# Suffix sums of the log decays: a prefix scan on VectorE and transposes, in place of products with triangular matrices

## The chip, the cores and the metric

One Trainium2 chip, 8 cores, each running the same program on its own part of the sequence; the cores do not exchange data. The time is the device time of the slowest core, in microseconds. PE is TensorE, DVE is VectorE, ACT is ScalarE, POOL is GpSimd, SP is SyncE, whose queue issues the DMAs.

## The reference

One layer of a hybrid block: sliding-window attention and gated linear attention (GLA) side by side, an output projection, and a SwiGLU FFN. The change touches only the decays of the GLA part. Cut to that:

```python
hn = rms_norm(h, norm1_w[l]); proj = hn @ w_in[l]          # h: 48 pads, 16 meta tokens, 2048 frames of 1024
gate_logit = (glr @ gla_gate_w2[l] + gla_gate_b[l])        # rank 16 -> 4 heads x 64 key features
log_a = log_sigmoid(gate_logit) / 16                       # per token and key feature; 0 where not valid
# per chunk of 64 tokens:
cum = cumsum(log_a, axis=2); total = cum[:, :, -1]
kdec = kc * exp(total - cum)                               # keys times the decay that follows them in the chunk
U = einsum('bncht,bnchv->bnhtv', kdec, vc); G = exp(total)
S = G * S + U                                              # scan over chunks
o = einsum('bncht,bnhtv->bnchv', qc, S_all)
```

Everything is float32.

## The kernel before, in words

Each core owns two tiles of 128 tokens (OWN = 2). It does not receive the GLA state of the cores ahead of it: it computes the keys and decays of all earlier tokens itself, 14 earlier tiles (PRE) in 7 groups of two (GROUPS), nearest first, and one edge tile (EDGE, with the meta tokens). The state at the start of its own part is the sum over all earlier tokens of key times decay-to-the-end times x, turned into values afterwards with the gv weights. So every earlier token needs the sum of the log decays of all tokens between it and the core's own part: a suffix sum over the sequence, per key feature.

All matmuls of float32 data run as three passes of fp32r operands (three_pass, L329): high part by low part, low by high, high by high. ScalarE makes the high parts, VectorE the low parts. The order of work on every engine is written out by hand in the five engine blocks; semaphores (wait_ge, then_inc) tie them.

The stages in time: the loads of the first weights and the q and kvg projections (to 44 us); the attention over the own tiles, interleaved with the key projections of tiles 0 to 7 (to 88 us); the loop over the groups of earlier tiles (88 to 180 us); the state, the output projection and the FFN (to the end).

In the group loop (L1338 on PE, L1509 on ACT, L1679 on DVE), round g does this on PE: prefix_sum of the group's two tiles (keys times x, 24 products of 512 columns, with the logits of group g+2 between), the key projection of one tile (keys_of, 24 products of 272 columns), decay_sums(g+1), the key projection of another tile, decay_carry(g+1), and rank_transpose. The decay work of a group is:

- logits (L532): gate logits with tokens on the partitions, features in the columns; gates (L542): abs, exp, ln on ACT; log_decay (L554): min(logit, 0) minus that, on DVE, into gb.
- la_split_hi on ACT (L588) and la_split_lo on DVE (L595): high and low parts, times vld, which is 0 for tokens that are not there.
- decay_sums (L603): products of the triangular matrix `later` and the all-ones matrix with both parts, added into the PSUM bank B_DECAY, which holds the running sums. decay_exp (L616) on ACT takes the exponential into gb. decay_carry (L623) adds `rest` and `ones` products, so that the bank holds the group's full sum for the next group.
- key_decay (L642) on DVE multiplies the keys kk by gb; key_hi on ACT and key_lo on DVE split the product for prefix_sum.

The own tiles do the same per chunk of 64 with `tri` (own_decays, L566, fp32 without a split), and the edge tile with edge_decay (L633).

ACT also computes the sum of squares of every tile (squares, L386, rows of line L391), from x_in, a pair of buffers that the DMA queue refills (load_x, L369) once DVE has split the x that it held (split_x_lo, L437, rows of line L439). On ACT squares(tile_no(g + 2, 1)) stands directly ahead of decay_exp(g + 1) (L1523, L1524). GpSimd turns the sums into the norm's scale.

Of the kernel before, what the change touches and what calls it, by code (L numbers as in the profile page):

```python
# [5 lines left out]
F32 = mybir.dt.float32  # L6
F32R = mybir.dt.float32r
# [38 lines left out]
C_ID, C_TRI, C_CHUNK, CONSTS = 0, P, 2 * P, 2 * P + 2  # L46

S_LATER, S_REST, S_ONES, S_ROW, S_MASK, S_W2 = 0, P, 2 * P, 3 * P, 3 * P + CH, 3 * P + CH + WIN
# [56 lines left out]
def build(nc, x, xt, w, n1w, n2w, fw, gw, sinks, consts, setup, valid, out):  # L105
    with ExitStack() as mem:
# [8 lines left out]
        ident, tri = cst[:, C_ID:C_ID + P], cst[:, C_TRI:C_TRI + P]  # L115
        carry = alloc("carry", [P, 3 * P], F32R)
        later, rest, ones = (carry[:, i:i + P] for i in (S_LATER, S_REST, S_ONES))
# [6 lines left out]
        vld = alloc("vld", [P, TILES])  # L124
# [38 lines left out]
        la_edge = alloc("la_edge", [P, GK])  # L163
        kk = alloc("kk", [P, 2, 2 * GK])
        la_hi = alloc("la_hi", [P, 2 * GK], F32R)
        la_lo = alloc("la_lo", [P, 2 * GK], F32R)
# [62 lines left out]
        gate_act, la_ready, edge_la = sem("gate_act"), sem("la_ready"), sem("edge_la")  # L229
        own_decay, own_exp, own_kdec = sem("own_decay"), sem("own_exp"), sem("own_kdec")  # L230
        la_hi_ready, la_lo_ready = sem("la_hi_ready"), sem("la_lo_ready")
        decay_ready, dec_out, carried = sem("decay_ready"), sem("dec_out"), sem("carried")
# [237 lines left out]

        def key_out(dve, n):
# [17 lines left out]
            if n > EDGE and n >= 4:  # L489

                dve.wait_ge(rank_ready, 1 if n - 4 < EDGE else (n - 4 - EDGE - 1) // 2 + 2)
# [14 lines left out]

        def rank_transpose(pe, c):
            tiles = chain_tiles(c)
            pe.wait_ge(kg_out, tiles[-1] + 1)
            if c == 0:  # L510
                pe.wait_ge(k_out, 1)
            else:
                pe.wait_ge(la_ready, c)
            if c == 1:
                pe.wait_ge(own_exp, 2)
# [16 lines left out]
        def logits(pe, c):  # L532

            pe.wait_ge(rank_lo, c + 1)
            if c == 0:
                pe.wait_ge(setup_done, 1)
            for j in range(len(chain_tiles(c))):
                ins = nc.tensor.matmul(bank[:, B_LOGIT, j * GK:(j + 1) * GK], rank_t[:, j * P:(j + 1) * P], w2[:],  # L538
                                       start=True, stop=True)
            ins.then_inc(logit_ready, 1)  # L540

        def gates(act, c):  # L542

            cols = slice(0, len(chain_tiles(c)) * GK)
            act.wait_ge(logit_ready, c + 1)
            if c > 0:
                act.wait_ge(la_ready, c)
# [6 lines left out]
        def log_decay(dve, c):  # L554

            cols = slice(0, len(chain_tiles(c)) * GK)
            dst = la_edge if c == LAST_CHAIN else gb
            dve.wait_ge(gate_act, 3 * c + 3)
            nc.vector.scalar_tensor_tensor(out=dst[:, cols], in0=bank[:, B_LOGIT, cols], scalar=0.0, in1=ga[:, cols],
                                           op0=ALU.min, op1=ALU.subtract).then_inc(la_ready, 1)  # L560
            if c == LAST_CHAIN:
                dve.wait_ge(la_ready, c + 1)
                nc.vector.tensor_scalar(la_edge[:], la_edge[:], vld[:, EDGE:EDGE + 1], None, ALU.mult).then_inc(edge_la, 1)


# [1288 lines left out]
```

## Time and profile before

| | us |
|---|---|
| median of 3 timed runs | 423.1 (422.45 to 424.31) |
| profiled execution, span of its slowest core (core 0) | 425.1 |
| spans of all 8 cores | 416.1 to 425.1 |
| PE busy, core 0 | 406.2 (96%) |
| DVE busy, ACT busy, POOL busy | 253.4 (60%), 222.5 (52%), 25.2 (6%) |
| mean granted PE clock, core 0 | 0.979 of full |

For the profiled execution there is no other time than its span. A busy PE is counted from the start of an instruction to its modelled end, and neighbours overlap; the chain of the work that ended last shows the time between them. The group loop is where PE is busy throughout, and DVE and ACT wait in turns.

### The profile page before, as it was taken

Reading aid. Unit: us, or ns where it says so; the run is one execution under the profiler, and the core shown is the slowest. Engines: PE = TensorE matmul, PEld = TensorE weight load, DVE = VectorE, ACT = ScalarE, POOL = GpSimd, SP = SyncE. Lnnn points to the kernel's source line nnn. Section 1 sums busy time; section 2 is a strip of 40 time slices with the busy share of each in tenths; the row PEclk is TensorE's granted clock in tenths of the full one; section 3 lists DMA queues with packets and bytes.
Section 4 is the critical chain, followed back from the end, with each engine's and each line's share of the span. In section 5 each row is a group of like instructions: output and inputs, shape, how many; then the busy total and the mean of one; then the engine's idle time right before and its main releaser. Section 6 shows DMA issues by size and latency. Waiting matters only on the chain.

```text
span 425.1 us, 5959 instructions; the slowest of 8 cores (416.1 to 425.1 us)
## 1 busy us (share of the span) xinstructions
PE 406.2 (96%) x2299; PEld 343.4 (81%) x2299; DVE 253.4 (60%) x368; ACT 222.5 (52%) x347; POOL 25.2 (6%) x48
## 2 busy tenths in 40 slices
PE   5987899999989999999999999999999999999993
PEld 2876888889979988878888888888888888888982
DVE  3554668667867875565886757446445445545515
ACT  3565356667587763665545455434434433534403
POOL 0010001002111220020010000000000000000001
PEclk8899799999999999999999999999999999999998
DMA  6997902426545624042545677556555566555302
GB/s 149 283 299 178 338 10 100 150 100 197 146 152 200 195 75 176 16 166 81 164 124 186 167 240 223 173 195 202 176 187 191 187 198 194 161 199 194 94 0 99
DMA packets 20906, 69.77 MB, mean 164 GB/s; under 512 B 2704, under 2 KB 2960, under 8 KB 20880
## 3 DMA queue, kind: packets, MB, share of 16 engines
q1 hardware_dynamic: 20880, 69.41, 52.0%
q8 instruction: 18, 0.29, 0.3%
q14 instruction: 8, 0.07, 0.0%
HBM read 68.35 MB, written 1.05 MB: 163 GB/s over the span
## 4 chain that ended last, share of the span: by engine, by line
PE 84%; DMA 9%; DVE 2%; ACT 2%; issue 1%; SPq 0%; POOLq 0%; POOL 0%; DVEq 0%; ACTq 0%
PE bank L331 25%; PE bank L333 24%; PE bank L332 24%; DMA stage<-in_w 7%; DMA x_in<-in_x 1%; PE bank L1148 1%; PE bank L766 1%; DVE w_lo L325 1%; PE bank L764 1%; ACT w_hi L310 1%; PE bank L609 1%; PE bank L627 1%; PE bank L696 1%; PE bank L538 0%; PE bank L1095 0%
## 5 line engine op out<-in xcount | busy, mean ns | idle before, releaser
L323 DVE TENSOR_TENSOR w_lo<-stage,w_hi 128x1024 fp32r<-128x1024 f32 x48 | 58.8, 1224 | 49.5 <-ACT w_hi L308 49.3
L308 ACT ACTIVATE w_hi<-stage 128x1024 fp32r<-128x1024 f32 x48 | 51.0, 1062 | 62.6 <-PE bank L333 53.7
L331 PE MATMUL bank<-w_hi,xo_lo 128*128 128x512 f32 (+1 forms) x192 | 72.9, 380 | 4.5 <-DVE w_lo L325 4.5
L333 PE MATMUL bank<-w_hi,xo_hi 128*128 128x512 f32 (+1 forms) x192 | 71.6, 373 | 0.0
L332 PE MATMUL bank<-w_lo,xo_hi 128*128 128x512 f32 (+1 forms) x192 | 71.5, 372 | 0.0
L323 DVE TENSOR_TENSOR wkg_lo<-stage,wkg_hi 128x1024 fp32r<-128x1024 f32 x26 | 32.7, 1256 | 30.1 <-ACT wkg_hi L308 30.1
L331 PEld LDWEIGHTS bank<-w_hi,xo_lo 128*128 128x128 f32 x192 | 36.8, 192 | 12.5 <-issue 4.2
L333 PEld LDWEIGHTS bank<-w_hi,xo_hi 128*128 128x128 f32 x192 | 36.8, 191 | 6.4
L332 PEld LDWEIGHTS bank<-w_lo,xo_hi 128*128 128x128 f32 x192 | 36.9, 192 | 6.0
L308 ACT ACTIVATE wkg_hi<-stage 128x1024 fp32r<-128x1024 f32 x26 | 27.6, 1060 | 26.7 <-PE bank L333 24.0
L331 PE MATMUL bank<-wkg_hi,xo_lo 128*128 128x512 f32 (+1 forms) x96 | 36.7, 382 | 4.4 <-ACT q_sb L809 4.4
L331 PE MATMUL bank<-wkg_hi,xt_lo 128*128 128x272 f32 (+1 forms) x128 | 39.2, 306 | 0.0
L332 PE MATMUL bank<-wkg_lo,xt_hi 128*128 128x272 f32 (+1 forms) x128 | 38.6, 302 | 0.0
L333 PE MATMUL bank<-wkg_hi,xt_hi 128*128 128x272 f32 (+1 forms) x128 | 38.6, 302 | 0.0
L333 PE MATMUL bank<-wkg_hi,xo_hi 128*128 128x512 f32 (+1 forms) x96 | 35.9, 374 | 0.0
L332 PE MATMUL bank<-wkg_lo,xo_hi 128*128 128x512 f32 (+1 forms) x96 | 35.9, 374 | 0.0
L331 PE MATMUL bank<-w_hi,xt_lo 128*128 128x512 f32 (+1 forms) x88 | 32.7, 372 | 0.0
L333 PE MATMUL bank<-w_hi,xt_hi 128*128 128x512 f32 (+1 forms) x88 | 32.6, 370 | 0.0
L332 PE MATMUL bank<-w_lo,xt_hi 128*128 128x512 f32 (+1 forms) x88 | 32.5, 370 | 0.0
L325 DVE SCALAR_TENSOR_TENSOR w_lo<-stage,n,w_hi 128x512 fp32r<-128x512 f32 x32 | 22.6, 749 | 15.2 <-ACT w_hi L310 15.0
L310 ACT ACTIVATE w_hi<-stage,n 128x512 fp32r<-128x512 f32 x32 | 21.4, 715 | 9.8 <-DMA stage<-in_w 8.7
L331 PEld LDWEIGHTS bank<-wkg_hi,xt_lo 128*128 128x128 f32 x128 | 24.1, 188 | 1.6 <-issue 0.6
(202 smaller groups left out, 740.1 us busy)
## 6 DMA issues: line engine op xcount, KB each, us to landing
stage<-in_w SPq DMA_DIRECT2D x87, 512.0 KB, 4.5
x_in<-in_x SPq DMA_DIRECT2D x16, 512.0 KB, 4.3
xt_in<-in_xt SPq DMA_DIRECT2D x15, 512.0 KB, 4.9
stage<-in_w SPq DMA_DIRECT2D x6, 256.0 KB, 8.0
xt_in<-in_xt SPq DMA_DIRECT2D x4, 256.0 KB, 7.3
x_own<-in_x SPq DMA_DIRECT2D x2, 512.0 KB, 9.4
out<-x_own SPq DMA_DIRECT2D x4, 256.0 KB, 2.4
stage<-in_w SPq DMA_DIRECT2D x2, 408.0 KB, 6.1
```

Of the source, the lines that this page charges most:

```text
L308: ins = nc.scalar.activation(hi, stage[n % STAGE][:, c], ACT.Copy)
L310: ins = nc.scalar.activation(hi, stage[n % STAGE][:, c], ACT.Copy, scale=n1[:, k:k + 1])
L323: ins = nc.vector.tensor_tensor(lo, stage[n % STAGE][:, c], hi.bitcast(F32), ALU.subtract)
L325: ins = nc.vector.scalar_tensor_tensor(out=lo, in0=stage[n % STAGE][:, c], scalar=n1[:, k:k + 1], in1=hi.bitcast(F32), op0=ALU.mult, op1=A ...
L331: nc.tensor.matmul(o, a_l, b_h, start=first, stop=False)
L332: nc.tensor.matmul(o, a_h, b_l, start=False, stop=False)
L333: return nc.tensor.matmul(o, a_h, b_h, start=False, stop=last)
L609: nc.tensor.matmul(bank[:, B_DECAY, :], later, la[:], start=g == 0 and i == 0, stop=False, skip_group_check=True)
L627: nc.tensor.matmul(bank[:, B_DECAY, :], rest, la[:], start=False, stop=False, skip_group_check=True)
L696: ins = nc.tensor.matmul(o, q_sb[r, 2 * hs_ + j, c * CH:(c + 1) * CH], windows[r, c * PREV:c * PREV + WIN], start=c != 0, stop=True)
L764: ins = nc.tensor.matmul(o, pt_own[:, head, q], values[0:CH, c + 1, v], start=False, stop=True)
L766: nc.tensor.matmul(o, pt_prev[:, head, q], values[:, c, v], start=True, stop=False)
```

## The change

The log decays are now computed with features on the partitions and tokens in the columns, so that a sum over tokens runs along a row. The logits product swaps its operands (w2 stationary, rank_t moving). gates makes two arrays: gr = relu(-logit) and ga = ln(1 + exp(-|logit|)); their sum is minus the log decay, before the 1/16. decay_cum on DVE runs tensor_tensor_scan over both, 256 tokens for each half of the features, started from the previous group's last sum; decay_exp takes exp of minus a sixteenth of it; decay_transposes on PE turns the result back to tokens on partitions, and key_decay reads it from PSUM. The earlier tiles and the meta tokens are laid out in reverse order by the host, so that a prefix sum is the suffix sum. A missing token gets a logit of 1e30 through one more row of the stacked rank operand (mask_row, a copy of one column on GpSimd for each tile), in place of the multiplication by vld. la_hi, la_lo, the triangular matrices and their loads (384 columns of setup, 130 of consts) go. decay_sums, decay_carry and edge_decay go.

```diff
         def gates(act, c):
...
-            nc.scalar.activation(ga[:, cols], bank[:, B_LOGIT, cols], ACT.Abs).then_inc(gate_act, 1)
-            act.wait_ge(gate_act, 3 * c + 1)
-            nc.scalar.activation(ga[:, cols], ga[:, cols], ACT.Exp, scale=-1.0).then_inc(gate_act, 1)
-            act.wait_ge(gate_act, 3 * c + 2)
-            nc.scalar.activation(ga[:, cols], ga[:, cols], ACT.Ln, bias=1.0).then_inc(gate_act, 1)
+            nc.scalar.activation(a, logit, ACT.Abs).then_inc(gate_act, 1)
+            nc.scalar.activation(r, logit, ACT.Relu, scale=-1.0).then_inc(gate_act, 1)
+            act.wait_ge(gate_act, GATE_STEPS * c + 1)
+            nc.scalar.activation(a, a, ACT.Exp, scale=-1.0).then_inc(gate_act, 1)
+            act.wait_ge(gate_act, GATE_STEPS * c + 3)
+            nc.scalar.activation(a, a, ACT.Ln, bias=1.0).then_inc(gate_act, 1)
...
+        def own_sums(dve):
+            dve.wait_ge(gate_act, GATE_STEPS)
+            for p in range(2):
+                for c in range(CHUNKS):
+                    v = slice(p * 2 * P + c * CH, p * 2 * P + (c + 1) * CH)
+                    ins = nc.vector.tensor_tensor_scan(cum[:, 1, p, c * CH:(c + 1) * CH], gr[:, v], ga[:, v], 0.0,
+                                                       ALU.add, ALU.add)
+            ins.then_inc(cum_ready, 1)
+            dve.wait_ge(cum_ready, 1)
+            sums = cum[:, 1, :, 0:2 * P].rearrange("q p (c n) -> q p c n", n=CH)
+            nc.vector.tensor_tensor(gb[:].rearrange("q (p c n) -> q p c n", p=2, n=CH),
+                                    sums[:, :, :, CH - 1:CH].to_broadcast([P, 2, CHUNKS, CH]), sums,
+                                    ALU.subtract).then_inc(own_rest, 1)
...
+        def decay_cum(dve, g):
+            b, n = g % 2, group_cols(g)
+            dve.wait_ge(gate_act, GATE_STEPS * (g + 1) + GATE_STEPS)
...
+                nc.vector.tensor_copy(cum[:, b, :, 0:1], cum[:, 1 - b, :, 2 * P:2 * P + 1]).then_inc(cum_start, 1)
+                start = [cum[:, 1 - b, p, 2 * P:2 * P + 1] for p in range(2)]
+            for p in range(2):
+                v = slice(p * 2 * P, p * 2 * P + n)
+                ins = nc.vector.tensor_tensor_scan(cum[:, b, p, 1:1 + n], gr[:, v], ga[:, v], start[p], ALU.add, ALU.add)
+            ins.then_inc(cum_ready, 1)
+
+        def decay_exp(act, g):
+            b, n = g % 2, group_cols(g)
+            act.wait_ge(cum_start, g + 1)
+            act.wait_ge(cum_ready, g + 2)
...
+            nc.scalar.activation(by_pair(gb[:], g + 1), cum[:, b, :, 0:n], ACT.Exp, scale=-1.0 / 16).then_inc(dec_out, 1)
+
+        def decay_transposes(pe, g):
+            pe.wait_ge(dec_out, g + 1)
...
+            for t in range(group_cols(g) // P):
+                for p in range(2):
+                    ins = nc.tensor.transpose(bank[:, B_DECAY, t * GK + p * P:t * GK + (p + 1) * P],
+                                              gb[:, p * 2 * P + t * P:p * 2 * P + (t + 1) * P], ident)
             ins.then_inc(decay_ready, 1)
...
         def key_decay(dve, g):
             cols = slice(0, GK if g == GROUPS else 2 * GK)
-            dve.wait_ge(dec_out, g + 1)
-            nc.vector.tensor_tensor(group_keys(g), group_keys(g), gb[:, cols], ALU.mult).then_inc(kdec_ready, 1)
+            dve.wait_ge(decay_ready, g + 1)
+            nc.vector.tensor_tensor(group_keys(g), group_keys(g), bank[:, B_DECAY, cols], ALU.mult).then_inc(kdec_ready, 1)
...
-                decay_sums(pe, 0)
                 keys_of(tile_no(2, 0))
-                decay_carry(pe, 0)
+                decay_transposes(pe, 0)
                 rank_transpose(pe, 2)
...
                     if g + 2 < GROUPS:
                         keys_of(tile_no(g + 2, 1))
-                        decay_sums(pe, g + 1)
+                        decay_transposes(pe, g + 1)
                     if g + 3 < GROUPS:
                         keys_of(tile_no(g + 3, 0))
-                        decay_carry(pe, g + 1)
                         rank_transpose(pe, g + 3)
...
                         squares(act, tile_no(g + 2, 0))
-                    la_split_hi(act, g + 1)
                     split_x_hi(act, act_copy, 2 * g + 4)
```

On ScalarE nothing else moves in the loop. Around the exponential of one group in the group loop (L391 is squares, L447 split_x_hi, L621 decay_exp, L652 key_hi; in the changed file the same are L388, L444, L635 and L663), ScalarE's order before:

```order
L404 ACTIVATE xt_hi<-xt_in 128x1024 [waits proj_done,xt_loaded1]
L391 ACTIVATE state,ss<-x_in 128x1024 [waits ss_ready,x_loaded1]
L593 ACTIVATE la_hi<-gb,vld 128x512 [waits carried,la_ready]
L447 ACTIVATE x_hi<-x_in 128x1024 [waits sum_done,x_hi_ready,x_loaded1]
L391 ACTIVATE state,ss<-x_in 128x1024 [waits ss_ready,x_loaded0]
L621 ACTIVATE gb<-bank 128x512 [waits decay_ready]
L652 ACTIVATE kd_hi<-kk 128x512 [waits sum_done,kdec_ready]
```

and after:

```order
L401 ACTIVATE xt_hi<-xt_in 128x1024 [waits proj_done,xt_loaded1]
L388 ACTIVATE state,ss<-x_in 128x1024 [waits ss_ready,x_loaded1]
L444 ACTIVATE x_hi<-x_in 128x1024 [waits sum_done,x_hi_ready,x_loaded1]
L388 ACTIVATE state,ss<-x_in 128x1024 [waits ss_ready,x_loaded0]
L635 ACTIVATE gb<-cum 128x512 [waits decay_ready,cum_ready,cum_start]
L663 ACTIVATE kd_hi<-kk 128x512 [waits sum_done,kdec_ready]
```

The exponential keeps its place behind both squares; its source is now cum, and it no longer waits for a product of its own group.

TensorE at the same group, between the last key product of one tile and the first prefix product of the next round, before (the rows left out are the other 23 key products of a tile):

```order
L333 MATMUL bank<-wkg_hi,xt_hi 128x272
L609 MATMUL bank<-la_hi,carry 128x512 [waits la_lo_ready]
L609 MATMUL bank<-la_lo,carry 128x512
L612 MATMUL bank<-la_hi,carry 128x256
L612 MATMUL bank<-la_lo,carry 128x256
L331 MATMUL bank<-wkg_hi,xt_lo 128x272 [waits kg_out,xt_lo_ready]
...
L627 MATMUL bank<-la_hi,carry 128x512 [waits dec_out]
L627 MATMUL bank<-la_lo,carry 128x512
L629 MATMUL bank<-la_hi,carry 128x256
L629 MATMUL bank<-la_lo,carry 128x256
L517 MATMUL bank<-cst,glr 96x128 [waits la_ready,kg_out]
```

and after (L646 is decay_transposes, L524 rank_transpose):

```order
L330 MATMUL bank<-wkg_hi,xt_hi 128x272
L646 MATMUL bank<-cst,gb 128x128 [waits kdec_ready,dec_out]
L646 MATMUL bank<-cst,gb 128x128 x3
L328 MATMUL bank<-wkg_hi,xt_lo 128x272 [waits kg_out,xt_lo_ready]
...
L524 MATMUL bank<-cst,glr 96x128 [waits mask_in,gate_act,kg_out]
```

The wait for dec_out, which stood behind a tile's 24 key products, now stands ahead of them, at the place of the wait for la_lo_ready.

TensorE at the start of the group part, where group 0's sums stood ahead of one tile's key products and its carry behind them; now (the rows left out are the key products), between the last attention product and the first prefix product:

```order
L775 MATMUL bank<-values,pt_own 64x64 x2
L328 MATMUL bank<-wkg_hi,xt_lo 128x272 [waits kg_out,xt_lo_ready]
...
L646 MATMUL bank<-cst,gb 128x128 [waits own_kdec,dec_out]
L646 MATMUL bank<-cst,gb 128x128 x3
L524 MATMUL bank<-cst,glr 96x128 [waits mask_in,gate_act,kg_out]
L524 MATMUL bank<-cst,glr 96x128
L328 MATMUL bank<-x_hi,kd_lo 128x512 [waits exp_done,swa_out,pt_prev_out,x_lo_ready,kd_lo_ready]
```

The transposes of group 0 stand behind the key products, with only the rank transposes between them and the first prefix product, which waits for kd_lo_ready.

The own tiles' products (own_decays) move on TensorE from the attention's second step to its fourth, and own_kdecs on VectorE with them.

## Rows read from the trace of the kernel before

**Rows 1.** The page: busy time by engine, and the chain that ended last by engine.
```profile
PE 406.2 (96%) x2299; PEld 343.4 (81%) x2299; DVE 253.4 (60%) x368; ACT 222.5 (52%) x347; POOL 25.2 (6%) x48
...
PE 84%; DMA 9%; DVE 2%; ACT 2%; issue 1%; SPq 0%; POOLq 0%; POOL 0%; DVEq 0%; ACTq 0%
```

**Rows 2.** The chain in order of time: start us, us, what.
```profile
72.04 0.86 PE bank L569 x2
72.90 0.79 PE bank L573 x8
...
100.87 0.46 PE bank L609 x2
101.33 0.24 PE bank L612 x2
104.59 0.47 PE bank L627 x2
105.06 0.24 PE bank L629 x2
...
182.31 0.43 PE bank L636 x2
...
260.13 0.87 PE bank L1148 x8
```

**Rows 3.** Timeline of TensorE, the first sums product of groups 1 to 5.
```profile
100.70 0.39 PE L609 MATMUL bank<-la_hi,carry 128*128 128x512 f32 x1
...
114.10 0.39 PE L609 MATMUL bank<-la_hi,carry 128*128 128x512 f32 x1
...
129.60 0.39 PE L609 MATMUL bank<-la_hi,carry 128*128 128x512 f32 x1
...
143.23 0.39 PE L609 MATMUL bank<-la_hi,carry 128*128 128x512 f32 x1
...
156.77 0.39 PE L609 MATMUL bank<-la_hi,carry 128*128 128x512 f32 x1
```

**Rows 4.** Timeline of ScalarE, the decay exponentials of groups 1 to 5.
```profile
102.15 0.58 ACT L621 ACTIVATE gb<-bank 128x512 f32<-128x512 f32 x1
...
116.92 1.06 ACT L391 ACTIVATE state<-x_in 128x1024 f32<-128x1024 f32 x1 [3.88 <-DMA x_in<-in_x]
...
117.98 0.58 ACT L621 ACTIVATE gb<-bank 128x512 f32<-128x512 f32 x1
...
131.63 0.58 ACT L621 ACTIVATE gb<-bank 128x512 f32<-128x512 f32 x1
...
145.15 0.58 ACT L621 ACTIVATE gb<-bank 128x512 f32<-128x512 f32 x1
...
157.81 0.58 ACT L621 ACTIVATE gb<-bank 128x512 f32<-128x512 f32 x1
```

**Rows 5.** Timeline of VectorE in groups 0 and 2.
```profile
88.80 0.69 DVE L645 TENSOR_TENSOR kk<-kk,gb 128x512 f32<-128x512 f32 x1 [0.45 <-ACT gb L621]
...
90.54 0.69 DVE L657 TENSOR_TENSOR kd_lo<-kk,kd_hi 128x512 fp32r<-128x512 f32 x1
...
109.38 1.23 DVE L439 TENSOR_TENSOR x_lo<-x_in,x_hi 128x1024 fp32r<-128x1024 f32 x1
```

**Rows 6.** Core 0 by stretches: us, busy us by engine, PEclk, DMA share, GB/s.
```profile
23.00:33.00 10.00, 8.93 (x43) 7.26 (x44) 5.44 (x12) 6.96 (x11) 1.50 (x4) 1.00 0.88 294
...
118.00:121.00 3.00, 1.66 (x7) 1.12 (x8) 1.96 (x4) 2.24 (x5) 0.74 (x2) 1.00 0.80 315
```

**Rows 7.** Core 1, timeline of TensorE: the idle time ahead.
```profile
41.27 0.36 PE L331 MATMUL bank<-wkg_hi,xo_lo 128*128 128x272 f32 x1 [2.72 <-ACT q_sb L809]
```

**Rows 8.** Core 1 behind that gap, columns as in Rows 6.
```profile
42.00:46.00 4.00, 4.00 (x23) 4.00 (x22) 1.95 (x3) 1.23 (x3) 0.74 (x2) 0.57 0.98 324
```

**Rows 9.** Core 4, timeline of TensorE: a longer idle time.
```profile
42.80 0.36 PE L331 MATMUL bank<-wkg_hi,xo_lo 128*128 128x272 f32 x1 [3.40 <-ACT q_sb L809]
```

**Rows 10.** Core 4 behind that gap, columns as in Rows 6.
```profile
42.00:46.00 4.00, 3.20 (x25) 3.23 (x26) 3.47 (x6) 2.88 (x5) 0.10 (x1) 1.00 1.00 294
```

More of the change, by code:

```diff
@@ L102, in slot_before, with build @@
     return RING_UNITS[r - back] if r >= back and not FIRST_WIDE <= r < FIRST_WIDE + WIDE - RING else None
-def build(nc, x, xt, w, n1w, n2w, fw, gw, sinks, consts, setup, valid, out):
+def build(nc, x, xt, w, n1w, n2w, fw, gw, sinks, consts, setup, far, out):
     with ExitStack() as mem:
@@ L114, in build @@
         cst = alloc("cst", [P, CONSTS])
-        ident, tri = cst[:, C_ID:C_ID + P], cst[:, C_TRI:C_TRI + P]
-        carry = alloc("carry", [P, 3 * P], F32R)
-        later, rest, ones = (carry[:, i:i + P] for i in (S_LATER, S_REST, S_ONES))
+        ident = cst[:]
         n1 = alloc("n1", [P, KT])
@@ L601, in build @@
-        A, Bq = slice(0, GK), slice(GK, 2 * GK)
-        def decay_sums(pe, g):
-            pe.wait_ge(la_lo_ready, g + 1)
-            if g == 0:
-                pe.wait_ge(own_exp, 1)
-            for i, la in enumerate((la_hi, la_lo)):
-                nc.tensor.matmul(bank[:, B_DECAY, :], later, la[:], start=g == 0 and i == 0, stop=False,
-                                 skip_group_check=True)
-            for la in (la_hi, la_lo):
-                ins = nc.tensor.matmul(bank[:, B_DECAY, Bq], ones, la[:, A], start=False, stop=True,
-                                       skip_group_check=True)
-            ins.then_inc(decay_ready, 1)
@@ L1224, in _ @@
                 units(6)
-                for dst, src in ((cst[:], consts), (setup_sb, setup), (gwb[:], gw), (sinki[:], sinks), (vld[:], valid)):
+                for dst, src in ((cst[:], consts), (setup_sb, setup), (gwb[:], gw), (sinki[:], sinks), (vld[:], far)):
                     sp.dma_start(dst, src).then_inc(c_in, 16)
@@ L1360, in _ @@
                 gg(2, 0)
-                decay_sums(pe, GROUPS - 1)
+                decay_transposes(pe, GROUPS - 1)
                 gg(3, 1)
@@ L1809 @@
     setup = np.zeros((P, SETUP), np.float32)
-    i = np.arange(P)
-    is_later = i[:, None] > i[None, :]
-    consts[:, C_ID:C_ID + P] = np.eye(P)
-    consts[:, C_TRI:C_TRI + P] = np.where((i[:, None] // CH == i[None, :] // CH) & is_later, 1 / 16, 0)
-    for c in range(2):
-        consts[c * CH:(c + 1) * CH, C_CHUNK + c] = 1 / 16
-    setup[:, S_LATER:S_LATER + P] = np.where(is_later, 1 / 16, 0)
-    setup[:, S_REST:S_REST + P] = np.where(is_later, 0, 1 / 16)
-    setup[:, S_ONES:S_ONES + P] = 1 / 16
+    consts[:, 0:P] = np.eye(P)
     setup[0::DH, S_ROW:S_ROW + CH] = 1
@@ L1822 @@
         setup[r:r + RANK + 1, S_W2:S_W2 + GK] = w2b
+    setup[2 * STACK // 3 + RANK + 1, S_W2:S_W2 + GK] = FAR
     shared = {
@@ L1845 @@
         xt = np.ascontiguousarray(tiles.reshape(TILES, P, KT, P).transpose(0, 3, 2, 1)).reshape(TILES, P, D)
-        in_maps.append({**shared, "x": tiles, "xt": xt, "valid": valid, "setup": first})
+        in_maps.append({**shared, "x": tiles, "xt": xt, "far": far, "setup": first})
     nc = bacc.Bacc("TRN2", target_bir_lowering=False)
```

172 lines of the change are left out of this document (80 added, 92 removed).

## The prediction, made before the changed kernel ran

> **What bounds the kernel now.** I read the page first. TensorE is busy for 406 of 425.1 us, 96%, and holds 84% of the chain that ended last; VectorE and ScalarE are busy 60% and 52% [rows 1]. So a product that leaves TensorE is worth its full time, as long as nothing makes TensorE wait in its place. Then I read the chain in order of time for what the decay products take back to back (a matmul's own duration overlaps its neighbours', so the chain's merged pieces are the price). Last I laid the timelines of TensorE and ScalarE side by side for the groups of earlier tiles, from 88 to 180 us, since that is where the change moves waits.
>
> **What TensorE saves.** Per group of two tiles, before: two products of 512 columns and two of 256 at L609/L612, 0.46 + 0.24 = 0.70 us, and the same four at L627/L629 for the carry, 0.47 + 0.24 = 0.71 us [rows 2]; 1.41 us. After: four fp32 transposes of 128x128. Eight such transposes in a row take 0.87 us at L1148 [rows 2], so four take 0.44. Saved: 0.97 us in each of seven groups, 6.8 us. The own tiles: L569 and L573 took 0.86 + 0.79 = 1.65 [rows 2], four transposes take 0.44: 1.2 saved. The edge: L636 took 0.43 [rows 2], two transposes 0.22: 0.2 saved. The logits keep two products of 256 columns with operands swapped: nothing. Sum 8.2 us.
>
> One rule speaks against the exchange. A transpose's own row in the grouped view says 272 ns where the chain spaces them 109 ns apart [rows 2]. The Trainium skill, TensorE: Matmul & The Clock Gate, Part 4, gives about 275 ns for a transpose inside a kernel; the trace agrees on the latency. If that were the spacing too, 28 transposes would cost 4.7 us more, and the row at L1148 says it is not.
>
> **What the new order makes TensorE wait for.** Before, group g's sums needed only the split log decays (L609 waits la_lo_ready), the exponential ran behind them while TensorE did a tile's 24 key products, and only the carry (L627) needed it. Now the exponential comes first: decay_transposes stands where decay_sums stood and waits dec_out. ScalarE's order did not follow. decay_exp(g) still stands behind squares of a tile whose x is loaded into the buffer that VectorE freed only after splitting the previous one, and ScalarE waits for that load. In group 2: VectorE ends the split at 110.61 [rows 5], the load lands at 116.9, squares ends 117.98, the exponential 118.56 [rows 4], while TensorE was at L609 at 114.10 [rows 3]. So the new wait for dec_out is, group by group, end of L621 less start of L609 [rows 3, 4]:
> group 1: 102.73 - 100.70 = 2.0; group 2: 118.56 - 114.10 = 4.5; group 3: 132.21 - 129.60 = 2.6; group 4: 145.73 - 143.23 = 2.5; group 5: 158.39 - 156.77 = 1.6. Sum 13.2 us. The whole chain starts from TensorE's own prefix sums, so taking products away elsewhere does not shorten it. Against it: five times 0.97 saved, 4.9, and 1.3 us of idle time in 118 to 121, where the carry already waited for the same exponential [rows 6]. Net **+7.0 us**. The key products behind the transposes (3.0 us) still cover key_decay, key_hi and key_lo, and the mask copies on GpSimd, which queue only behind a tile's rstd.
>
> Group 0: its exponential is early, but the transposes now stand behind the key products that used to cover the chain, with one rank transpose (0.2) left as cover. Behind them on VectorE: key_decay 0.6, split_x_lo 1.1 to 1.2, key_lo 0.7 [rows 5], with 0.6 for the transposes to come out: 3.1 us from the first transpose to prefix_sum(0), of which TensorE works 0.66. A wait of 2.5 less 0.97 saved: **+1.5 us**. Without the split in the chain it would be +0.9, with a late exponential +3. VectorE's split_x_lo(2) itself ends about 1 us later than now, and on SyncE's queue load_x(7) and load_xt(9) wait for it; both are needed 4 us or more behind prefix_sum(0), so I cost that at nothing (1 us if a load is slow).
>
> Group 6: ScalarE has no load ahead of it there: **-1.0**. Edge: the first gv products cover the exponential: **-0.2**.
>
> Own tiles: own_sums is eight scans of 64 and one 512-wide difference on VectorE, ahead of attention_out(1), in place of one 0.7 us pass. No row shows a scan. The nearest are two-input passes of 512 at 0.69 us [rows 5], 1.04 ns an element over 0.16 fixed: eight scans take 1.2 us at that rate, 1.7 at half of it. I take half, because each element waits for the last, and keep both. The Trainium skill, DVE: opcode table, instruction layouts, handler registers and perf-mode slots, section 6, says that the built-in scan runs at half throughput; no row here shows it, and the full rate would take 0.5 us off. VectorE then frees swa_out 1.7 to 2.4 us later than now and TensorE, which arrives 1.65 us earlier, stands about 1.0 us in sum at prob_transposes. So 1.2 saved, 1.0 given back: **-0.2** (-1.2 to +0.6). In the groups two scans of 256 take about 1.3 us for the 1.4 of the two passes removed, where VectorE has idle time. ScalarE gains a Relu (0.6) and loses la_split_hi (0.7) a group.
>
> Start: setup and consts shrink by 384 and 130 columns, 263 KB; at 294 GB/s in 23 to 33 us, when the loads set the end of TensorE's wait [rows 6], **-0.9 us** (0 if it lands in a gap).
>
> Sum with TensorE's clock unchanged: 7.0 + 1.5 - 1.0 - 0.2 - 0.2 - 0.9 = +6.2 us: 431.3 against the profiled 425.1. That execution stands 2.0 above the median of 423.1, so 429.3.
>
> **The clock.** Six new waits, five of 1.6 to 2.6 us and one of 4.5, fall where TensorE now works without a break. Core 1 shows what one can cost: it stood 2.72 us [rows 7], and in 42 to 46 its granted clock was 0.57 of full, that is mostly at 1.2 GHz [rows 8]; 0.43 x 4 = 1.7 us lost. Core 4 stood 3.40 us and stayed at 2.4 GHz [rows 9, 10]. Of the eight cores' waits at that place, from 1.7 to 4.8 us, six were followed by the lower clock. The slowest core counts, so I take three of the six waits at 1.7 each: +5.1 (0 to 10.2). **Forecast: 423.1 + 6.2 + 5.1 = 434.4 us.**
>
> **Rivals.** (1) The waits come, the clock stays: 429.3, with one drop 431. For it: waits of 0.7 to 1.0 us in group 2 left the clock at 1.00 [rows 6]; against it, core 1. The Trainium skill, TensorE: Matmul & The Clock Gate, section Why this matters for your kernels, warns only of idle gaps longer than five of these six; core 1's row disagrees. (2) Five or six drops, or late loads on every core as in group 2: 439 to 441. (3) The loads land sooner, since the groups come less often: with x landed 2 us earlier the waits shrink to under a microsecond and the savings pay for them: 421 to 425. It decides at a landing 1.5 us earlier; the load is one of 512 KB behind the xt load, and rows 4 show it landing late in all five. (4) Faster: ScalarE reaches the exponential before TensorE reaches the transposes in every group, so that the whole 8.2 + 0.9 counts: 414. It takes an x load that lands 1.6 to 4.5 us earlier than in the rows, as L621 ends that much behind the start of L609 [rows 3, 4]; no row speaks for it. (5) The change does not do what it says, for instance scans several times slower than a pass: at 2 us a scan VectorE sets the pace of each group, +5 more.
>
> **Chances.** Forecast (two to four drops, 432 to 437) 0.45; rival 1, 0.27; rival 2 and 5 together 0.13; rival 3, 0.08, half of it within 0.5%; rival 4, 0.07. 0.5%, 2.1 us, is about what a measurement of this kernel can tell from no change. Faster: 0.07 + 0.01 = 0.08; within: 0.06; slower: 0.86. The range 427.5 to 440 holds the forecast, rival 1 with its own spread of 1.8 below and most of rival 2.
>
> **What would show it.** Right: TensorE idle ahead of the transposes of groups 1 to 5, released by the gb exponential on ScalarE, 1.5 to 4.5 us each, that in turn behind squares waiting for x_in; idle 2 to 3 us ahead of prefix_sum(0), released by kd_lo; granted clock below 1.00 in 90 to 170 us on the slowest core; scans of 256 near 0.7 us. The forecast is wrong if those gaps are under 1 us, or if the granted clock stays at 1.00 behind all of them (then 429 to 431).

## The result, and the profile of the changed kernel

| | before | after |
|---|---|---|
| device time, median, us | 423.3 (422.45 to 424.31, 4 runs) | 434.5 (433.40 to 437.21, 4 runs) |
| ratio, 95% interval | | 1.0247 (1.0223 to 1.0271) |
| profiled execution, us | 425.1 span, slowest core 0 | 434.05; span 432.2, slowest core 5 |
| PE busy | 96% | 94% |

The changed kernel is 2.5% slower: 11.2 us. One of its four executions, the 437.21, is a slow one, with one die behind the other at a lower clock, and the ratio leaves it out.

The page of the changed kernel, where it answers to [rows 1]:

```profile
PE 404.2 (94%) x2266; PEld 341.2 (79%) x2266; DVE 255.0 (59%) x383; ACT 221.4 (51%) x349; POOL 29.0 (7%) x63
...
PE 78%; DMA 11%; DVE 4%; issue 3%; ACT 2%; SPq 1%; POOLq 0%; POOL 0%; DVEq 0%; ACTq 0%
```

TensorE does less, and its share of the chain that ended last fell from 84 to 78%. What came in is DMA and VectorE, and they come in as a loop. The waits of TensorE on core 5 from 60 us on (engine, line waited for: us in total, times, longest us):

```profile
PE bank L646 <- ACT gb L635: 10.9, 5, 2.6
PE bank L328 <- DVE kd_lo L668: 2.3, 1, 2.3
PE bank L744 <- issue: 1.1, 1, 1.1
```

L646 is the transpose in decay_transposes, L635 the exponential. In the timeline of TensorE on core 5 they stand where [rows 3] had the first sums product:

```profile
70.22 0.60 PE L744 MATMUL bank<-cst,probs 128*64 128x128 f32 x4 [1.10 <-issue]
90.52 0.50 PE L328 MATMUL bank<-x_hi,kd_lo 128*128 128x512 f32 x1 [2.30 <-DVE kd_lo L668]
101.94 0.66 PE L646 MATMUL bank<-cst,gb 128*128 128x128 f32 x4 [2.29 <-ACT gb L635]
118.21 0.66 PE L646 MATMUL bank<-cst,gb 128*128 128x128 f32 x4 [1.99 <-ACT gb L635]
133.50 0.86 PE L646 MATMUL bank<-cst,gb 128*128 128x128 f32 x4 [2.55 <-ACT gb L635]
149.67 0.66 PE L646 MATMUL bank<-cst,gb 128*128 128x128 f32 x4 [1.89 <-ACT gb L635]
166.16 0.66 PE L646 MATMUL bank<-cst,gb 128*128 128x128 f32 x4 [2.19 <-ACT gb L635]
```

What held the exponential is in the timeline of ScalarE, which answers to [rows 4], for groups 2 and 3:

```profile
116.49 1.06 ACT L388 ACTIVATE state<-x_in 128x1024 f32<-128x1024 f32 x1 [2.11 <-DMA x_in<-in_x]
117.54 0.61 ACT L635 ACTIVATE gb<-cum 128x512 f32<-128x512 f32 x1
...
131.77 1.06 ACT L388 ACTIVATE state<-x_in 128x1024 f32<-128x1024 f32 x1 [2.66 <-DMA x_in<-in_x]
132.83 0.61 ACT L635 ACTIVATE gb<-cum 128x512 f32<-128x512 f32 x1
```

The chain in order of time tells the rest of the loop for group 2 (start us, us, what):

```profile
110.53 0.70 DVE x_hi L432
111.26 1.24 DVE x_lo L436
112.56 3.90 DMA x_in<-in_x
116.62 0.83 issue
118.21 0.66 PE bank L646 x4
```

VectorE splits x when TensorE has ended the first of the group's two prefix sums; that frees the buffer, the load takes 3.9 us, then come squares and the exponential: 118.21 - 110.53 = 7.7 us. TensorE from the same event does its remaining prefix sum and 24 key products and arrives at 118.21 - 1.99 = 116.22, 5.7 us behind it. The five groups give 7.6 to 8.2 against 5.68 to 5.69. So the wait is built in: TensorE stands about 2 us in every group on this core. Over all eight cores and five groups it stands 1.19 to 3.42 us, 1.9 in the mean.

The clock. Core 5 by stretches, columns as in [rows 6]:

```profile
102.00:106.00 4.00, 4.00 (x23) 4.00 (x24) 1.95 (x4) 1.86 (x3) 0.42 (x2) 0.64 0.38 135
118.00:122.00 4.00, 3.79 (x31) 3.79 (x32) 2.54 (x5) 2.02 (x4) 1.07 (x2) 1.00 0.74 271
134.00:138.00 4.00, 4.00 (x22) 4.00 (x21) 1.95 (x4) 1.86 (x3) 0.14 (x2) 0.60 0.65 214
150.00:154.00 4.00, 4.00 (x23) 4.00 (x22) 2.11 (x5) 1.86 (x3) 0.70 (x2) 0.61 0.80 252
```

Three times TensorE ran mostly at 1.2 GHz behind a wait, and behind the waits at 118.21 and 166.16 it did not. Summing 4 us times (1 - granted clock) over all stretches from 82 to 202 us gives 5.1 us on core 5, and over the eight cores 5.1, 3.4, 3.4, 3.4, 5.1, 5.1, 6.8, 5.2: steps of 1.7 us, two to four a core. The kernel before has 0.0 on all eight.

Where the time went, as means over the eight cores of one profiled execution each (from the timelines of TensorE: first score product, first product of prefix_sum(0), first transpose of sum_transposes; the span):

| us | first score product | from there to prefix_sum(0) | from there to sum_transposes | from there to the end | clock lost, 82 to 202 |
|---|---|---|---|---|---|
| before | 51.0 | 38.6 | 99.4 | 232.6 | 0 |
| after | 47.5 | 40.3 | 107.6 | 232.3 | 4.7 |

The stretch of the groups costs 8.3 us. The waits for gb sum to 9.5 in the mean of the cores; 9.5 + 4.7 of clock - 4.9 and 1.2 of products saved = 8.1. On core 5, whose start is 0.4 later than in the run before, the stretch costs 10.4.

The four stages add up to 6.1 us and not to 11.2, because the profiled execution of the kernel before was a long one. The spans of its eight cores average 421.6 us; in the 30 executions timed beside experiments 1 to 4, 7 and 8 and the first version of 9 they average 418.7. The excess lies at the start: the first score product stands at 48.2 in the mean in the profiles of experiments 4 and 6, which have the same start as the kernel before. Against 48.2 the start of the changed kernel is 0.7 us earlier and not 3.4, and the mean core is about 9 us slower. The rest of the 11.2 is the slowest core, which lies further above the mean in the changed kernel.

### The profile page after: what moved, and what is told of

It reads as the page before. It is cut to its first block, busy times and chain, and to the rows that moved or that the text cites. A ratio compares the mean times of both kernels' runs of the same rounds, so it can differ in the third digit from the quotient of the medians.

```text
span 432.2 us, 5940 instructions; the slowest of 8 cores (423.8 to 432.2 us)
## 1 busy us (share of the span) xinstructions
PE 404.2 (94%) x2266; PEld 341.2 (79%) x2266; DVE 255.0 (59%) x383; ACT 221.4 (51%) x349; POOL 29.0 (7%) x63
## 4 chain that ended last, share of the span: by engine, by line
PE 78%; DMA 11%; DVE 4%; issue 3%; ACT 2%; SPq 1%; POOLq 0%; POOL 0%; DVEq 0%; ACTq 0%
PE bank L328 24%; PE bank L330 23%; PE bank L329 23%; DMA stage<-in_w 6%; DMA x_in<-in_x 5%; DVE x_lo L436 2%; PE bank L1159 1%; PE bank L646 1%; PE bank L777 1%; DVE w_lo L322 1%; PE bank L775 1%; DVE x_hi L432 1%; SPq L1237 1%; ACT w_hi L307 1%; ACT gb L635 1%
## 5 line engine op out<-in xcount | busy, mean ns | idle before, releaser
L328 PEld LDWEIGHTS bank<-w_hi,xo_lo 128*128 128x128 f32 x192 | 37.1, 193 | 11.6 <-issue 4.3
L328 PE MATMUL bank<-wkg_hi,xt_lo 128*128 128x272 f32 (+1 forms) x128 | 41.9, 327 | 0.0
L330 PE MATMUL bank<-wkg_hi,xt_hi 128*128 128x272 f32 (+1 forms) x128 | 40.6, 317 | 0.0
L329 PE MATMUL bank<-wkg_lo,xt_hi 128*128 128x272 f32 (+1 forms) x128 | 40.6, 317 | 0.0
L328 PEld LDWEIGHTS bank<-wkg_hi,xt_lo 128*128 128x128 f32 x128 | 26.3, 205 | 1.7 <-issue 0.6
L329 PEld LDWEIGHTS bank<-wkg_lo,xt_hi 128*128 128x128 f32 x128 | 26.2, 205 | 0.8
```

What stands on the lines that cost most here:

```text
L328: nc.tensor.matmul(o, a_l, b_h, start=first, stop=False)
L329: nc.tensor.matmul(o, a_h, b_l, start=False, stop=False)
L330: return nc.tensor.matmul(o, a_h, b_h, start=False, stop=last)
```

## The experiments

All ratios are to the kernel before, run on the same chip beside it.

**1. The exponential ahead of squares.** The cause that the prediction names, taken away by order alone:

```diff
                     split_x_hi(act, act_copy, 2 * g + 4)
+                    decay_exp(act, g + 1)
                     if g + 2 < GROUPS:
                         squares(act, tile_no(g + 2, 1))
-                    decay_exp(act, g + 1)
                     key_hi(act, g + 1)
```

> The changed kernel with decay_exp(g+1) one place earlier on ScalarE: ahead of squares(tile_no(g+2,1)) instead of behind it. Theory (the order on ScalarE makes the waits): the five waits for gb ahead of decay_transposes of groups 1 to 5, 9.9 to 10.9 us in sum on the slowest cores, go to under 0.3 each; TensorE then reaches the prefix sums sooner and stands there for kd_lo about 1 us in groups 1 to 4, since VectorE still splits two weight units ahead of key_decay; two of the three drops of the clock go with the waits, 1.65 us each: 434.5 - 10.4 + 4 - 3.3 = about 425 (422 to 427). Rival (the scans or the transposes themselves, not the place of the exponential, set the time): the wait stays with another releaser and the time stays at 433 to 436.

Measured: 422.0 us, ratio 0.9975 (0.9952 to 0.9998). One call moved up on ScalarE is worth 12 us, more than the whole loss. The waits of TensorE on core 5 from 60 us on:

```profile
PE bank L328 <- DVE kd_lo L668: 3.2, 5, 2.3
PE bank L524 <- DVE glr L498: 1.2, 3, 0.5
```

No wait for gb is left; the new ones for kd_lo behind group 0 are 0.9 us in four, where I had expected about 4. The stretch of the groups takes 97.3 us in the mean, and the clock lost is 0.9. What is left of it stands behind group 0's wait, for instance on this core:

```profile
90.00:94.00 4.00, 4.00 (x15) 3.30 (x14) 0.68 (x2) 2.10 (x4) 0.00 (x0) 0.71 0.95 324
```

The rival, that scans and transposes cost by themselves, falls: both are still in this version.

**2. The waits filled.** To price the clock apart from the waits:

```diff
+                        n = tile_no(g + 2, 1)
+                        key_proj(pe, n, 0, True)
-                        keys_of(tile_no(g + 2, 1))
+                        keys_of(n)
                         decay_transposes(pe, g + 1)
```

(The added call does part 0's 12 products as a sum of their own; keys_of starts it anew.)

> The changed kernel with 12 of the 24 key products of tile_no(g+2,1) done once more in front (272 columns each, 1.5 us, their sum is overwritten): the same place and the same exponential, but TensorE works through most of what it stood. Theory (part of the loss is the granted clock that falls behind the waits): the waits of groups 1 to 5 shrink from 1.9 to 2.6 us to 0.4 to 1.1, which by itself moves no end, and the clock stays at 1.00 from 100 to 170 us; the slowest core then loses two or three drops of 1.65 us less: 434.5 - 4 = 430.5 (429 to 432), for more work on TensorE. Rival (the clock falls for another reason, or its fall costs nothing): 434.5 within 1, or more.

Measured: 428.2 us, ratio 1.0129 (1.0095 to 1.0164). With 7.5 us more work on TensorE the kernel is 6.3 us faster. Waits and clock on core 5:

```profile
PE bank L646 <- ACT gb L635: 0.9, 2, 0.7
```

```profile
102.00:106.00 4.00, 4.00 (x21) 3.36 (x21) 2.02 (x3) 3.17 (x6) 0.00 (x0) 1.00 0.01 4
...
134.00:138.00 4.00, 4.00 (x25) 3.55 (x24) 3.96 (x6) 3.57 (x5) 1.32 (x2) 1.00 0.70 212
```

The clock lost falls from 4.7 to 0.9 in the mean, the stretch of the groups from 107.6 to 103.4: 4.2 against 3.8. The clock is a cost of its own, as large as half the waits. The time fell by more than the 4 expected; the slowest core is another one in each execution, so a difference of medians isn't the difference of one core. The waits themselves did not go everywhere: 0.4 to 3.2 us of them are left on the eight cores.

**3. Group 0's transposes ahead of the key products.**

```diff
-                keys_of(tile_no(2, 0))
                 decay_transposes(pe, 0)
+                keys_of(tile_no(2, 0))
                 rank_transpose(pe, 2)
```

> The changed kernel with decay_transposes(0) ahead of keys_of(tile_no(2,0)) on TensorE. Theory: the exponential of group 0 has been ready for some us there, the 24 key products cover key_decay, key_hi and key_lo again, and the wait of 2.30 us for kd_lo ahead of prefix_sum(0) goes to under 0.3: 434.5 - 2.3 = 432.2, and 1.6 us less where the clock fell at 86 to 94 us on the slowest core: 430.6 to 432.5. Rival (something else on VectorE, the attention's output or split_x_lo, holds kd_lo): the wait stays and the time with it, 434 to 435.

Measured: 432.1 us, ratio 1.0210 (1.0170 to 1.0250). On core 5:

```profile
PE bank L646 <- ACT gb L635: 10.0, 5, 2.7
...
PE bank L328 <- DVE kd_lo L668: 0.3, 1, 0.3
```

The wait of 2.30 is 0.3, and the stretch up to prefix_sum(0) is 2.1 us shorter. The clock lost falls from 4.7 to 3.4 in the mean.

**4. The same wait with the old arithmetic.** The kernel before, and only the cover of the carry taken away:

```diff
                         decay_sums(pe, g + 1)
+                        decay_carry(pe, g + 1)
                     if g + 3 < GROUPS:
                         keys_of(tile_no(g + 3, 0))
-                        decay_carry(pe, g + 1)
```

(and likewise where the gate products stand in place of the keys)

> The kernel before, with its own arithmetic, and decay_carry(g+1) directly behind decay_sums(g+1) on TensorE in groups 1 to 5, so that nothing stands between the place where TensorE arrives and the exponential. Theory (an uncovered wait for the exponential behind squares is what costs, whichever arithmetic makes the sums): waits of about 1.3, 3.8, 1.9, 1.8 and 0.9 us, 9.7 less the 1.3 already idle, and two or three drops of the clock: 423.3 + 8.4 + 4 = about 435 (432 to 438). Rival (the scans and transposes are what is slow): 423 to 425.

Measured: 432.7 us, ratio 1.0233 (1.0196 to 1.0270). No scan and no transpose of decays is in it, and it is as slow as the change within 2 us; it also keeps the 8 us of products that the change saves. On core 5:

```profile
PE bank L627 <- ACT gb L621: 6.9, 5, 2.3
```

The waits sum to 4.7 to 6.9 us on the eight cores, 5.7 in the mean, where I had expected 9.7. The one late load of [rows 4] is part of that: with the mean of the other four in its place the expectation would be 7.4, still too high. Four of eight cores had one drop of the clock, where I had expected two or three. The stretch of the groups grows by 6.6 us in the mean, which is these waits and 0.85 of clock.

**5. The scans twice.**

```diff
+                nc.vector.tensor_tensor_scan(again[:, p, 0:n], gr[:, v], ga[:, v], start[p], ALU.add, ALU.add)
                 ins = nc.vector.tensor_tensor_scan(cum[:, b, p, 1:1 + n], gr[:, v], ga[:, v], start[p], ALU.add, ALU.add)
```

> The changed kernel with both scans of each group done twice, the first time into a buffer that nothing reads: 1.35 us more on VectorE in each of seven groups and at the edge. Theory (the scans lie in VectorE's idle time and the exponential waits for squares, not for them): 434.5 within 1.0. Rival (the scans pace the groups): 1 us or more for each of seven groups, 440 or more.

Measured: 445.6 us, ratio 1.0216 (1.0099 to 1.0333), against 1.0247 with the scans once. The rival's 440 would be 1.04, outside the interval; whether the time stays within 1 us the ratio is too wide to tell. (This run, experiment 6 and two runs of experiment 9 were on a chip where the kernel before takes 433.7 us, 10 us more than elsewhere; there only ratios compare.) The profile tells more. Some 9.5 us more work on VectorE leave the waits for gb as they were, 8.0 to 10.7 us on the eight cores and 9.4 in the mean, and the stretch of the groups takes 107.5 us against 107.6. Core 5 (L648 and L637 are L646 and L635 of the changed kernel):

```profile
PE bank L648 <- ACT gb L637: 10.6, 5, 3.0
```

Ahead of the groups they are not free: a new wait of 0.6 us for xt_lo stands there, and the stretch up to prefix_sum(0) takes 41.0 to 42.5 us where it took 40.3.

**6. The same order for the old arithmetic.** decay_exp ahead of squares in the kernel before:

> The kernel before, with its own arithmetic, and decay_exp(g+1) ahead of squares(tile_no(g+2,1)) on ScalarE, as in the experiment that brought the changed kernel from 434.5 to 422.0. Theory (only an exponential that TensorE waits for gains by the place; here the carry stands 3 us later on TensorE and is covered but for 1.3 us in group 2): 423.5 less 0 to 1.3: 422.2 to 423.5. Rival (the place is worth as much to any arithmetic): 411 to 415.

Measured: ratio 1.0028 (0.9991 to 1.0065): no gain. The place is worth what TensorE waits there, and in the old order the profile shows no wait for the exponential on seven cores and one of 0.63 us on core 0.

**7. The constants as wide as before.**

```diff
-CONSTS = P
+CONSTS = 2 * P + 2
-S_ROW, S_MASK, S_W2 = 0, CH, CH + WIN
+S_ROW, S_MASK, S_W2 = 3 * P, 3 * P + CH, 3 * P + CH + WIN
```

> The changed kernel with its two constant tables as wide as before (258 columns and 384 more, 263 KB that nothing reads). Theory (the smaller tables let every load behind them land sooner): 0.9 us more, 435.4, with the weight units of 23 to 33 us that much later. Rival (the saving lay in a gap of the loads): 434.5 within 0.4.

Measured: 436.4 us, ratio 1.0300 (1.0275 to 1.0326), 1.9 us above the change. The two ratios differ by 0.0053, and from their intervals the difference is known to 0.0035, so 0.8 to 3.7 us: the 0.9 expected is not excluded. Waits of core 0, here:

```profile
PE bank L328 <- ACT q_sb L820: 4.1, 1, 4.1
```

The code of q_copy waits for the setup table, but that is not what held it. VectorE has taken the table (L1640, the last step, at 30.1 to 30.5 us on core 0) 11 us before ScalarE copies q, and 7 to 11 us before on all eight cores. What stands directly ahead of the copy in ScalarE's order is the split of a weight unit that waits for its load:

```profile
L1640 DVE TENSOR_TENSOR w<-q_sb,w x1: 414/414/414, 30.1 to 30.1; 32x256 fp32r<-32x256 f32 x1
```

```profile
40.74 0.93 ACT L307 ACTIVATE wkg_hi<-stage,n 128x272 fp32r<-128x272 f32 x2 [2.92 <-DMA stage<-in_w]
41.58 1.06 ACT L820 ACTIVATE q_sb<-bank 128x512 f32<-128x512 f32 x2
```

It is the pattern of the exponential once more. How much of TensorE's wait for q_sb the tables make, single profiles can't tell. In the mean of the cores it is 3.1 us here, 3.3 in the kernel before, and 2.2 and 2.1 in experiments 4 and 6, all with wide tables; it is 1.4 in the changed kernel and 1.1 to 2.7 in its other versions, with narrow ones. All eight cores show a lower clock at 38 to 46 us here, as on this one (core 5), and in the changed kernel two do; in the kernel before it is six, in experiment 6 two.

```profile
42.00:46.00 4.00, 4.00 (x22) 4.00 (x22) 2.17 (x3) 1.70 (x3) 0.84 (x3) 0.57 0.91 332
```

**8. own_sums behind attention_out(1).**

```diff
                 row_max(dve, 2)
-                own_sums(dve)
                 split_xt_lo(dve, 5)
                 attention_out(dve, 1)
+                own_sums(dve)
```

> The changed kernel with own_sums behind attention_out(1) on VectorE instead of ahead of it, and nothing else. Theory (the eight scans and the difference, 2.2 us, hold back swa_out): the wait of 1.10 us ahead of prob_transposes goes, 434.5 - 1.1 = 433.4. Rival (TensorE meets own_decays before the exponential is there, since own_sums now ends 1 us later): a wait of about 1 at own_decays instead, 434.5.

Measured: 435.0 us, ratio 1.0279 (1.0247 to 1.0310): no gain, and not for the rival's reason. On core 5:

```profile
PE bank L646 <- ACT gb L635: 10.9, 5, 3.8
...
PE bank L777 <- DVE pt_prev L760: 1.5, 1, 1.5
```

The wait ahead of prob_transposes is gone, and one of 1.5 stands ahead of weighted_values, for prev_probs(2), which the scans now push back. VectorE works almost without a break from 62 to 75 us in the changed kernel (13.6 of the 16 us from 60 to 76 here); what is put there comes out somewhere.

**9. All orders together.** First with five edits: experiments 1, 3 and 8, key_lo(0) ahead of split_x_lo(2), and a weight unit's splits behind key_lo.

> The changed kernel's arithmetic with five edits of order: the exponential ahead of squares (measured alone: 422.0), the transposes of group 0 ahead of the key products (alone: 432.1), key_lo(0) ahead of split_x_lo(2), own_sums behind attention_out(1), and the splits of a weight unit behind key_lo in groups 2 to 5. Theory (all of the loss is waits and the clock behind them, so with each wait gone the 8.2 us of products saved show): 422.0 less 2.3 for group 0, 1.65 for the clock behind it, 1.1 at prob_transposes and 0.9 of small waits: 416 (414.5 to 418), 1.2% to 2.1% below the kernel before. Rival (the scans and the extra Relu make VectorE or ScalarE set the pace of a group): 421 to 422, with new waits behind log decays or rank copies.

Measured: 423.2 us, ratio 0.9986 (0.9960 to 1.0011): 7 us above the forecast. On core 3, TensorE and ScalarE in group 1:

```profile
100.70 1.11 PE L646 MATMUL bank<-cst,gb 128*128 128x128 f32 x4 [2.31 <-ACT gb L635]
```

```profile
97.08 1.06 ACT L401 ACTIVATE xt_hi<-xt_in 128x1024 fp32r<-128x1024 f32 x1 [3.60 <-DMA xt_in<-in_xt]
```

split_x_lo(2), which now stands behind key_lo(0), frees the buffer of load_x(7), and the xt load stands behind that one on SyncE's queue. The price I had put at nothing, "1 us if a load is slow", is a wait for gb of 0.4 to 2.3 us on six cores here and none on two, with a drop of the clock on core 3. Experiment 8's wait of 1.5 is on all eight, with a lower clock behind it on seven. How much later that load starts by the swap is argued from the order, not measured. Then with these two undone or mended: key_lo(0) stays behind the split, and split_x(1) goes behind row_max(3), which leaves VectorE room for the scans.

```diff
                 row_max(dve, 2)
-                own_sums(dve)
                 split_xt_lo(dve, 5)
                 attention_out(dve, 1)
+                own_sums(dve)
                 key_out(dve, 4)
-                split_x(dve, 1)
                 prev_probs(dve, 2)
                 row_max(dve, 3)
+                split_x(dve, 1)
```

> The changed kernel's arithmetic with four edits of order: the exponential ahead of squares, the transposes of group 0 ahead of the key products, the splits of a weight unit behind key_lo in groups 2 to 5, and own_sums behind attention_out(1) with split_x(1) moved behind row_max(3), so that prev_probs(2) isn't held back; key_lo(0) stays behind split_x_lo(2), which had held back the loads of x and xt for groups 1 and 2 in the version with five. Theory (the loss is waits alone): no wait over 0.5 us from 60 to 170 us and no drop of the clock there: 422.0 for the exponential alone, less 2.0 for group 0, less 1.1 at prob_transposes, less 0.9 of small waits and up to 1.65 of clock: 417 (415.5 to 418.5). Rival (split_x(1) 2 us later delays load_x(6) and load_xt(7) behind it on SyncE's queue): a wait of 1 to 2 us for the key products of tile 7 at about 80 us, 419 to 421.

> As the version with four edits of order, but own_sums and split_x(1) stay where the change put them. Theory: the wait of 1.1 us ahead of prob_transposes stays, all else as in the other: 418 (416.5 to 419.5). Rival (group 0 moved forward brings the prefix sums to the x loads, so that the gain comes back as waits in groups 1 and 2): 420 to 422.

Measured, both on the chip of experiment 5: ratios 0.9921 (0.9883 to 0.9959) and 0.9918 (0.9883 to 0.9952), which doesn't tell them apart. The first again, elsewhere:

> The version with four edits of order once more, since the kernel before took 433.7 us on the chip of its first run and 423.6 on the others, so that its 429.6 can't be set beside the 422.0 of the exponential alone. Theory (the waits taken out since then are worth what the rows say): 3 to 4 us of waits less than the exponential alone plus one drop of the clock, 417 to 418.5 where the kernel before takes 423.5, a ratio of 0.985 to 0.988. Rival (TensorE without gaps meets a lower granted clock that lasts, 0.81 from 94 to 106 us and in parts of 200 to 400 us, as on the first chip): a ratio of 0.990 to 0.995, as there.

Measured: 421.0 us beside 425.4 of the kernel before, ratio 0.9899 (0.9876 to 0.9922): 1.0% faster than the kernel before, and the only version of the change with no clock lost from 82 to 202 us on any core. The ratio lies between theory and rival, short of the 0.985 to 0.988 that the sum gave, and its interval touches both. The rival's mechanism is not there: this profile shows no stretch at 0.81 on any core. Its waits on core 0 from the start on:

```profile
PE bank L328 <- DVE w_lo L322: 4.9, 4, 2.4
PE bank L328 <- ACT q_sb L820: 3.9, 1, 3.9
PE bank L1285 <- DVE glr L1622: 1.6, 1, 1.6
PE bank L328 <- DVE kd_lo L668: 0.8, 4, 0.3
PE bank L524 <- DVE glr L498: 0.7, 3, 0.4
```

What is left is the same load by another way. Timelines of TensorE and ScalarE in group 2 on core 0:

```profile
115.68 0.42 PE L524 MATMUL bank<-cst,glr 128*96 128x128 f32 x2 [0.43 <-DVE glr L498]
116.28 0.50 PE L328 MATMUL bank<-x_hi,kd_lo 128*128 128x512 f32 x1 [0.18 <-DVE kd_lo L668]
```

```profile
112.81 1.06 ACT L388 ACTIVATE state<-x_in 128x1024 f32<-128x1024 f32 x1 [2.34 <-DMA x_in<-in_x]
```

squares still waits for x; it no longer holds the exponential, but rstd, the tile's key_out and through it the rank transpose and key_lo. A group takes 12.7 to 14.0 us here from transposes to transposes in groups 1 to 5, and 13.4 to 15.5 before on core 0, of which 0.97 was to go; the shortest round in experiment 1 took 12.5. The two rounds on core 0 of 12.7 and 14.0 us hold the same products, so about 1 us a group is waiting. That it is that load's is read from group 2 alone, and that a further x buffer would bring it is argued, not tried.

## Why the prediction came out as it did

The forecast was 434.4 us, +11.3; measured 434.5, +11.2. That the sum is right to 0.1 us is luck: the mechanism is as predicted, but several terms missed and cancelled.

- **The five waits for the exponential** were to sum to 13.2 us (2.0, 4.5, 2.6, 2.5, 1.6). They are 10.9 on the slowest core and 9.5 in the mean (7.5 to 10.9): the mechanism as predicted, with squares and x_in as releasers, and the size too large. The mis-sized step is "end of L621 less start of L609, group by group", from one core and one execution. The same subtraction on all eight cores of that profile gives 10.6 to 13.2, 11.6 in the mean: core 0 is the highest, by the 4.5 that rested on a load that ScalarE waited 3.88 us for. The 2.1 us between 11.6 and 9.5 are left open.
- **The idle time taken off, 1.3 us**, was misread. The busy time of [rows 6] doesn't say what TensorE waited for; its timeline on core 0 does:

```profile
118.61 0.50 PE L627 MATMUL bank<-la_hi,carry 128*128 128x512 f32 x1 [0.63 <-ACT gb L621]
119.91 0.42 PE L517 MATMUL bank<-cst,glr 128*96 128x128 f32 x2 [0.34 <-DVE glr L492]
120.73 0.50 PE L331 MATMUL bank<-x_hi,kd_lo 128*128 128x512 f32 x1 [0.40 <-DVE kd_lo L657]
```

  Only 0.63 is the carry's wait for the exponential, and the other seven cores show none. This error made the sum smaller, the one before made it larger: 13.2 - 1.3 = 11.9 against 10.9 on the slowest core.
- **The clock**: three drops at 1.7 us, +5.1. Core 5 has three at 1.7, the cores two to four. Experiment 2 shows that they cost what they seem to. This term was the least certain, and without it the forecast would have been 429.3, below every run of the changed kernel.
- **Group 0**: a wait of 2.5, less 0.97. Measured 2.30, on all eight cores alike; experiment 3 removes it.
- **Own tiles**: TensorE to stand 1.0 at prob_transposes; it stands 1.10. Eight scans take 1.56 us against the 1.7 at half rate, and the stretch up to prefix_sum(0) costs 1.6 us more where my terms for it gave 1.3.
- **The start**: -0.9 is neither confirmed nor refuted. Experiment 7 gives 0.8 to 3.7 us, and against the profiles of experiments 4 and 6 the first score product stands 0.7 us earlier in the mean. On core 5, the slowest, it stands 0.4 later than in the kernel before; the time is that of the slowest core.
- **Transposes in the place of products**: four take 0.41 us from the first to the next key product (118.21 to 118.62), 0.44 predicted.
- **Rival 1**, the clock stays: no. **Rival 3**, loads land sooner: no. The load of group 2 does not come late on core 5 (on core 2 TensorE still stands 3.42 us there), but the loads hang on TensorE's own prefix sums, 3.90 and 4.20 us each in the two groups of core 5's chain, so a wait of 2 us remains and not one under a microsecond. **Rival 4** at 414 us needed an exponential in time; experiment 1 makes it so and gives 422.0, 8 us above, because the other waits and the load behind rstd stay. **Rival 5**, scans that pace the groups: no, by experiment 5.

On the pages cited. The Trainium skill, DVE: opcode table, instruction layouts, handler registers and perf-mode slots, section 6, puts the scan at half throughput; the rows by shape on core 5 agree, at 676 and 737 ns for 256 elements where a pass over 512 takes 692:

```profile
L624 DVE TENSOR_TENSOR_SCAN cum<-gr,cum,ga 128x256 f32<-128x256 f32 x12 | 8.3, 737 | 0.0
...
L624 DVE TENSOR_TENSOR_SCAN cum<-gr,ga 128x256 f32<-128x256 f32 x2 | 1.3, 676 | 0.0
...
L579 DVE TENSOR_TENSOR gb<-cum 128x512 f32<-128x512 f32 x1 | 0.7, 692 | 0.0
```

The Trainium skill, TensorE: Matmul & The Clock Gate, section Why this matters for your kernels, warns of longer idle gaps than these; here gaps of 1.89, 2.29 and 2.55 us were followed by 1.2 GHz, and the measurement decides.

## What to carry to other kernels

When a change turns a covered dependence into one that TensorE meets at once, look at what stands ahead of its producer in that engine's order: here one squares that waits for a load cost 12 us, and one swap of two calls brought it back. Find the event that releases both sides, here TensorE's own prefix sum, to see whether the wait returns in every round, and size it on all cores, not on one. Before crediting idle time against it, look at what each piece of that idle time waited for. Price the clock with each short wait on an otherwise full TensorE, and test that by filling the wait with work that is thrown away.

## What the runs showed of the hardware that I had not expected

- The length of a gap doesn't tell whether the clock falls behind it: on core 5 it fell after 2.29, 2.55 and 1.89 us and not after 2.30, 1.99 and 2.19. What does is open. A drop behind these gaps cost the same each time: 1.7 us.
- More work made the kernel faster: 7.5 us of products thrown away saved 6.3 us.
- On one chip the kernel before took 433.7 us instead of 423 to 425, and in the profiles taken there the granted clock is 0.81 for whole stretches with no gap ahead, between the two levels that the gaps move it between. In experiment 6 all four cores of die 1 show it from 98 to 102 us, core 4 as here (and the kernel before, with nearly the same order on TensorE, has 1.00 there on the other chip):

```profile
98.00:102.00 4.00, 4.00 (x23) 3.60 (x22) 2.38 (x5) 2.47 (x5) 0.08 (x1) 0.81 0.23 94
```

The Trainium skill, TensorE: Matmul & The Clock Gate, Part 1, section Seeing it yourself, describes a peak-current limit that sets all cores of a die to 13/16 of the clock, 0.81, once three of them run dense matmuls; the four cores agree with the figure. With all eight cores running, though, most stretches on the other chips are at 1.00, and 0.81 stands there for a few stretches of single executions (22 to 38 us on core 0 of the changed kernel, none in the kernel before from 22 us on); the measurement decides. No run here tells what makes the chips differ.
